# Seven half-size products a tile for the gate and up projections of a dense feed-forward

### What is the reference?

```python
D_FF = ((8 * D_MODEL // 3 + 255) // 256) * 256          # 2816

def swiglu(h, w_gate, w_up, w_down):
    return (jax.nn.silu(h @ w_gate) * (h @ w_up)) @ w_down

def second_block(x, ...):
    h = x
    ...
            h = h + retnet_gla_mixer(hn, ...)
            h = h + swiglu(rms_norm(h, norm_ffn_g[l]), ffn_w_gate[e], ffn_w_up[e], ffn_w_down[e])
        else:
            h = h + hgrn2_mixer(hn, ...)
            h = h + moe_swiglu(rms_norm(h, norm_ffn_g[l]), ...)
    return rms_norm(h, final_norm_g)
```

### What does the change do?

Per hidden tile, the tokens are cut in two halves of 512 and the contraction in two halves of four blocks; the two column blocks are gate and up. The product of these 2x2 blocks is made as seven products of four matmuls each, instead of eight (Strassen's scheme in Winograd's form). Four sums of token blocks (`s1` to `s4`, 4x512 a partition) are made once, the one `s3` over the place of its operand. Four sums of weight blocks (4x128 a partition) are made on VectorE for every tile, one of them in place. Every product goes to a PSUM bank of its own or to one that was freed within the tile; ScalarE copies the first out of PSUM, VectorE adds the seven up in seven additions, ScalarE takes silu twice from SBUF, and VectorE multiplies twice. The tiles of a pair are now i and i + 11, so that the two weight buffers serve the two halves of the hidden width.

The token sums need room: the mixer before stores the residual into DRAM chunk by chunk, the sums stand in its place, and it is fetched back as the loop ends, before the down projection adds into it.

```diff
+    s1, s2, s4 = A.at(2048, 4, 512), A.at(0, 4, 512), A.at(4096, 4, 512)
+    a11, a12, a21, a22 = xt[:, 0:4, 0:512], xt[:, 4:8, 0:512], xt[:, 0:4, 512:T], xt[:, 4:8, 512:T]
+    s3 = a21
+    t1, t2, t4 = (A.at(6144 + 512 * i, 4, P) for i in range(3))
+    p1, u2, u3, g0 = (A.at(47104 + 512 * i, 512) for i in range(4))
+    u1, g1 = p1, u3
     xs = [A.at(47104, D), A.at(48128, D)]
     ss, sq, rs = (g.small.at(NT * i, NT) for i in range(3))
-    UP = 2 * FF_T
+    PAIRS = FF_T // 2 - 1
+    N = 2 * PAIRS
...
-    sums = [(A.at(47104, 8, P), A.at(49152, K - 8, P)), (A.at(22016, 8, P), A.at(23040, K - 8, P))]
+    sums = [(xt[:, 6:8, 0:512].rearrange("p a (b t) -> p a b t", t=P), A.at(49152, K - 8, P)), (A.at(47104, 8, P), A.at(48128, K - 8, P))]
...
+            def fetch_x(t, sem):
+                sp.dma_start(g.x[:, t, :], g.x_dram[t * P:(t + 1) * P, :]).then_inc(sem, 16)
...
-                credit(sp, landed[b], 32)
+                load(1 + b * K, b)
             load_low(1, 1, 0, b11)
             load_low(1, 1, 1, b11)
-            with sp.Fori(1, FF_T // 2) as i:
+            with sp.Fori(2, FF_T // 2) as i:
                 for b in range(2):
-                    sp.wait_ge(mm, i * 4 + (2 * b - 2))
-                    load(i * 2 + b, b)
-            sp.wait_ge(mm, UP - 2)
+
+                    sp.wait_ge(pm, i * 14 + (7 * b - 21))
+                    load(i + b * K, b)
+            sp.wait_ge(pm, 7 * (N - 1))
             load_low(1, 1, 2, b11)
-            sp.wait_ge(mm, UP)
+            sp.wait_ge(g.x_away, 16 * NT)
+            sp.wait_ge(pm, 7 * (N - 1) + 2)
+            for t in (0, 1):
+                fetch_x(t, x_low)
+            sp.wait_ge(pm, 7 * (N - 1) + 5)
+            for t in (2, 3):
+                fetch_x(t, x_low)
+            sp.wait_ge(pm, 7 * N)
             sp.dma_start(high, quarter(2, 1)).then_inc(b21, 16)
+            for t in range(4, NT):
+                fetch_x(t, x_high)
...
+            def product(bank, left, right):
+                for k in range(4):
+                    last = nc.tensor.matmul(g.ps[:, bank, :], right[:, k, :], left[:, k, :], start=(k == 0), stop=(k == 3))
+                last.then_inc(pm, 1)
+
             with pe.Fori(1, FF_T // 2) as i:
                 for b in range(2):
-                    pe.wait_ge(landed[b], i * 32 + 32)
-                    for half in range(2):
-                        pe.wait_ge(hidden, i * 4 + (2 * b + half + 1))
-                        for a in range(2):
-                            for k in range(KD):
-                                last = nc.tensor.matmul(g.ps[:, 4 * b + 2 * half + a, :], buf[b][:, k, a * P:(a + 1) * P], xt[:, k, half * 512:(half + 1) * 512],
-                                                        start=(k == 0), stop=(k == KD - 1))
-                        last.then_inc(mm, 1)
+                    gate, rise = buf[b][:, :, 0:P], buf[b][:, :, P:2 * P]
+                    pe.wait_ge(landed[b], i * 32)
+                    pe.wait_ge(hidden, 2 * b + 2)
+
+                    pe.wait_ge(taken, i * 12 + (6 * b - 8))
+                    product(4 * b, a11, gate[:, 0:4, :])
+
+                    pe.wait_ge(taken, i * 12 + (6 * b - 7))
+                    pe.wait_ge(t_made, i * 4 + (2 * b - 3))
+                    product(4 * b + 1, s2, t2)
+
+                    pe.wait_ge(taken, i * 12 + (6 * b - 6))
+                    product(4 * b + 2, a12, gate[:, 4:8, :])
+                    if b == 0:
+                        pe.wait_ge(s_made, 1)
+                    product(4 * b + 3, s3, rise[:, 0:4, :])
+
+                    pe.wait_ge(p1_made, i * 2 + (b - 1))
+                    product(4 * b, s1, t1)
+
+                    pe.wait_ge(taken, i * 12 + (6 * b + 1))
+                    pe.wait_ge(t_made, i * 4 + (2 * b - 2))
+                    product(4 * b + 1, a22, t4)
+
+                    pe.wait_ge(taken, i * 12 + (6 * b + 2))
+                    product(4 * b + 2, s4, rise[:, 4:8, :])
...
-                    pe.wait_ge(hidden, UP + 2)
...
+                elif n == 0:
+                    pe.wait_ge(taken, 12 + 6 * (N - 1))
...
-            with act.Fori(0, FF_T // 2) as i:
-                for j in range(4):
-                    act.wait_ge(mm, i * 4 + (j + 1))
-                    act.wait_ge(hidden, i * 4 + (j + 1))
-                    nc.scalar.activation(tmp[:, j, :], g.ps[:, 2 * j, :], ACT.Silu).then_inc(silu, 1)
+            for j in range(4):
+                act.wait_ge(mm, j + 1)
+                nc.scalar.activation(tmp[:, j, :], g.ps[:, 2 * j, :], ACT.Silu).then_inc(silu, 1)
+            act.wait_ge(hidden, 4)
+            with act.Fori(1, FF_T // 2) as i:
+                for b in range(2):
+
+                    act.wait_ge(pm, i * 14 + (7 * b - 13))
+                    act.wait_ge(hid, i * 4 + (2 * b - 3))
+                    nc.scalar.activation(p1, g.ps[:, 4 * b, :], ACT.Copy).then_inc(p1_made, 1)
+
+                    act.wait_ge(taken, i * 12 + (6 * b + 2))
+                    nc.scalar.activation(g0, g0, ACT.Silu).then_inc(g0_silu, 1)
+
+                    act.wait_ge(taken, i * 12 + (6 * b + 5))
+                    nc.scalar.activation(g1, g1, ACT.Silu).then_inc(g1_silu, 1)
...
-            credit(dve, hidden, 4)
-
-            def up(i, j):
-                dve.wait_ge(silu, i * 4 + (j + 1))
-                row = h[:, ds(i * 2 + j // 2, 1), (j % 2) * 512:(j % 2 + 1) * 512] if not isinstance(i, int) else h[:, i * 2 + j // 2:i * 2 + j // 2 + 1, (j % 2) * 512:(j % 2 + 1) * 512]
-                V.tensor_tensor(row.rearrange("p a n -> p (a n)"), tmp[:, j, :], g.ps[:, 2 * j + 1, :], ALU.mult).then_inc(hidden, 1)
+
+            def up(j):
+                dve.wait_ge(silu, j + 1)
+                V.tensor_tensor(h[:, K * (j // 2), (j % 2) * 512:(j % 2 + 1) * 512], tmp[:, j, :], g.ps[:, 2 * j + 1, :], ALU.mult).then_inc(hidden, 1)
+
+            def weights_a(b):
+
+                V.tensor_tensor(t1, buf[b][:, 0:4, P:2 * P], buf[b][:, 0:4, 0:P], ALU.subtract)
+                dve.drain()
+                V.tensor_tensor(t2, buf[b][:, 4:8, P:2 * P], t1, ALU.subtract)
+                V.tensor_tensor(buf[b][:, 0:4, P:2 * P], buf[b][:, 4:8, P:2 * P], buf[b][:, 0:4, P:2 * P], ALU.subtract).then_inc(t_made, 1)
+
+            def weights_b(b):
+                dve.drain()
+                V.tensor_tensor(t4, buf[b][:, 4:8, 0:P], t2, ALU.subtract).then_inc(t_made, 1)
+
+            def take(i, b, then):
+
+                def bank(j):
+                    return g.ps[:, 4 * b + j, :]
+
+                def row(half):
+                    r = h[:, ds(i + b * K, 1), half * 512:(half + 1) * 512] if not isinstance(i, int) else h[:, i + b * K:i + b * K + 1, half * 512:(half + 1) * 512]
+                    return r.rearrange("p a n -> p (a n)")
+
+                dve.drain()
+                dve.wait_ge(p1_made, i * 2 + (b - 1))
+                dve.wait_ge(pm, i * 14 + (7 * b - 12))
+                V.tensor_tensor(u2, p1, bank(1), ALU.add).then_inc(taken, 1)
+                dve.wait_ge(pm, i * 14 + (7 * b - 11))
+                V.tensor_tensor(g0, p1, bank(2), ALU.add).then_inc(taken, 1)
+                dve.drain()
+                dve.wait_ge(pm, i * 14 + (7 * b - 10))
+                V.tensor_tensor(u3, u2, bank(3), ALU.add).then_inc(taken, 1)
+                dve.drain()
+                dve.wait_ge(pm, i * 14 + (7 * b - 9))
+                V.tensor_tensor(u1, u3, bank(0), ALU.add)
+                V.tensor_tensor(u2, u2, bank(0), ALU.add).then_inc(taken, 1)
+                if then is not None:
+                    dve.wait_ge(landed[1 - b], i * 32 + 32 * b)
+                    weights_a(1 - b)
+                dve.wait_ge(pm, i * 14 + (7 * b - 8))
+                V.tensor_tensor(g1, u3, bank(1), ALU.add).then_inc(taken, 1)
+                if then is not None:
+                    weights_b(1 - b)
+                else:
+                    dve.drain()
+                    sum_tokens(0, ((0, 8), (8, K - 1)))
+                dve.wait_ge(g1_silu, i * 2 + (b - 1))
+                V.tensor_tensor(row(1), g1, u1, ALU.mult).then_inc(hid, 1)
+                dve.wait_ge(pm, i * 14 + (7 * b - 7))
+                V.tensor_tensor(u2, u2, bank(2), ALU.add).then_inc(taken, 1)
+                dve.drain()
+                dve.wait_ge(g0_silu, i * 2 + (b - 1))
+                V.tensor_tensor(row(0), g0, u2, ALU.mult).then_inc(hid, 1)
...
+                dve.wait_ge(x_low, 64)
+                if m != 2:
+                    dve.wait_ge(x_high, 64)
...
-            with dve.Fori(0, FF_T // 2 - 1) as i:
-                for j in range(4):
-                    up(i, j)
-            last_pair = FF_T // 2 - 1
-            up(last_pair, 0)
-            up(last_pair, 1)
+            credit(dve, taken, 12)
+            credit(dve, hid, 2)
+            up(0)
+            dve.wait_ge(g.x_away, 16 * NT)
+            V.tensor_tensor(s1, a21, a22, ALU.add)
             dve.drain()
```

(50 more changed lines are left out.)

### What did one profiled run look like?

The page is one execution under the profiler, slowest core; times in us unless marked ns, Lnnn a source line. Parts: engine busy times, 40 slices in busy tenths (PEclk is TensorE's granted clock), DMA queues, the critical chain, the costliest instruction groups (busy, mean ns, idle before and its releaser), DMA issues. The chain is left out here.

```text
span 5534.1 us, 53368 instructions
## 1 busy us (share of the span) xinstructions
PE 5372.5 (97%) x21295; PEld 3630.3 (66%) x21295; DVE 1286.6 (23%) x2385; ACT 1037.4 (19%) x1823; POOL 67.4 (1%) x92
## 2 busy tenths in 40 slices
PE   8989999999999999999999799999999999999996
PEld 4445544455444444444666688888888888889996
DVE  3334422344000023311664200000000110010113
ACT  3511212233000000330443110101011111111011
POOL 0000000000000000000000000000000000000001
PEclk9999999999999999999999899999999999999998
DMA  5152023211111113333221445554645555464657
GB/s 192 38 210 79 12 91 106 106 38 41 46 38 38 38 63 120 128 114 118 73 73 50 155 136 173 159 149 147 175 144 155 163 167 167 146 188 148 186 163 247
DMA packets 676555, 661.12 MB, mean 119 GB/s; under 512 B 17079, under 2 KB 598714, under 8 KB 674362
## 3 DMA queue, kind: packets, MB, share of 16 engines
q1 hardware_dynamic: 653896, 606.62, 34.9%
q0 software_dynamic: 9680, 35.66, 1.7%
q10 hardware_dynamic: 12834, 16.82, 0.9%
HBM read 560.48 MB, written 98.57 MB: 119 GB/s over the span
## 5 line engine op out<-in xcount | busy, mean ns | idle before, releaser
L3485 PE MATMUL psum<-arena 128*128 128x272 f32 (+4 forms) x7168 | 1568.8, 382 | 6.9 <-issue 4.1
L3485 PEld LDWEIGHTS psum<-arena 128*128 128x128 f32 x7168 | 1362.3, 190 | 212.1 <-issue 8.9
L3501 PE MATMUL psum<-arena 128*128 128x272 f32 (+4 forms) x3584 | 798.9, 384 | 8.7 <-DMA arena<-in_moe_w_down 5.8
L3501 PEld LDWEIGHTS psum<-arena 128*128 128x128 f32 x3584 | 680.9, 191 | 108.9 <-DMA arena<-in_moe_w_down 6.1
L1359 PE MATMUL psum<-arena 128*128 128x512 f32 x1280 | 549.5, 592 | 0.0
L3367 DVE TENSOR_TENSOR arena<-arena,psum 128x512 f32 x224 | 154.0, 687 | 1422.3 <-ACT arena L3427 1422.3
L1359 PEld LDWEIGHTS psum<-arena 128*128 128x128 f32 x1280 | 243.2, 190 | 306.1 <-issue 306.1
L1737 PE MATMUL psum<-arena 128*128 128x512 f32 (+2 forms) x664 | 288.8, 593 | 1.9 <-PEq L99 1.9
L3427 ACT ACT_TABLE_LOAD x112 | 143.7, 1283 | 768.0 <-PE psum L3485 768.0
L1380 PE MATMUL psum<-arena 128*128 128x512 f32 x616 | 265.0, 592 | 0.0
L3427 ACT ACTIVATE arena<-psum 128x512 f32<-128x512 f32 x224 | 133.8, 597 | 573.7 <-PE psum L3485 572.4
(11 more groups left out here) (459 smaller groups left out, 4514.7 us busy)
## 6 DMA issues: line engine op xcount, KB each, us to landing
arena<-in_moe_w_gate SPq DMA_DIRECT2D x112, 1024.0 KB, 5.0
arena<-in_moe_w_up SPq DMA_DIRECT2D x112, 1024.0 KB, 7.5
arena<-in_moe_w_down SPq DMA_DIRECT2D x64, 1792.0 KB, 8.3
y_dram<-zeros SPq DMA_DIRECT2D x1, 22528.0 KB
arena<-in_c_w_in SPq DMA_DIRECT2D x8, 2048.0 KB, 9.6
arena<-in_ab_w_in SPq DMA_DIRECT2D x7, 2048.0 KB, 7.8
z_dram<-arena SPq DMA_DIRECT2D x52, 256.0 KB, 2.2
arena<-z_dram SPq DMA_DIRECT2D x8, 1664.0 KB, 6.8
```

The lines of the kernel that those rows point to most:

```text
L3485: last = nc.tensor.matmul(g.ps[:, 2 * f + a, 0:N], wup[b][:, k, a * 256 + f * P:a * 256 + (f + 1) * P], xt[:, k, 0:N], start=(k == 0), sto ...
L3501: last = nc.tensor.matmul(g.ps[:, 4 + b, 0:N], wdn[b][:, k, :], hid[:, k, 0:N], start=(k == 0), stop=(k == EF_T - 1))
```

### How long did it take before?

| | before |
|---|---|
| median of 3 runs | 5542.15 us (5533.84 to 5547.27) |
| the profiled execution's own time | 5535.94 us |
| its span in the trace | 5534.1 us |
| TensorE busy over the span | 5372.5 us (97%) |
| VectorE, ScalarE busy | 1286.6 us (23%), 1037.4 us (19%) |
| mean granted TensorE clock | 0.985 of full speed |
| the loop over gate and up (L1359) | 1451 to 2001 us of the span |
| the down projection (L1380) | 2001 to 2270 us |

### Faster or slower?

Run time went down by 1.2%.

| | before | after |
|---|---|---|
| median | 5542.66 us (4 runs, 5533.84 to 5547.27) | 5476.59 us (4 runs, 5467.15 to 5481.61) |
| ratio | | 0.988, 95% interval 0.9865 to 0.9896 |
| profiled execution's own time, its span | 5535.94 us, 5534.1 us | 5477.45 us, 5475.6 us |
| TensorE busy | 5372.5 us | 5317.9 us |
| VectorE busy, ScalarE busy | 1286.6 us, 1037.4 us | 1442.0 us, 1037.4 us |

The kernel is 66 us faster by the medians; by the interval, 58 to 75 us.

What follows compares the result with a forecast made beforehand. TensorE was taken to bound the loop over gate and up, never idle at full clock, so removed matmuls leave the time if other engines keep pace. 5542.15 - 68.7 + 4 = 5477 us, between 5464 and 5496 us.

Steps and rivals of the forecast that it cites:

- The main term: Loop over gate and up: 4 matmuls fewer per tile at 0.859 us, 3.43 us, over 20 tiles 68.7 us less.
- The step that the other engines keep pace: Loop, per 24.0 us tile: VectorE gains 8.5 us, ScalarE about 4.4 us; sums are ready before products need them.
- one size a little off: Loop, VectorE: six 512-element operations within SBUF per tile, each about half of 1.22 us, 3.7 us together.
- one term that was not there: Loop, ScalarE: one or two table loads of 1.28 us in each tile, within about 4.4 us.
- The strongest way to end slower: Loop: VectorE's 8.5 us exposed in each of 20 tiles adds 170 us, about 5643 us; any slower result 0.04.
- The allowance of 4 us: Loop's edges and semaphore waits before each product: 4 us added to the time.
- The residual's trip through DRAM: Storing and fetching the residual around the loop, 4 MB each way, meets nearly idle queues.

### Why was the prediction right?

The forecast was 5477 us, 66 us less; 5476.6 us were measured. The cause is 80 fewer matmuls, of 0.859 us each, on TensorE, which was busy without a gap in the loop over gate and up before the change and is after it.

The main term was 4 matmuls less in each of 20 tiles at the step of 0.859 us, 68.7 us. In the traces the loop went from 549.4 to 480.7 us, 68.7 us less, and the step stayed 0.859 us. With the seventh product issued a second time in every tile, and all else of the change kept, the loop was 549.3 us again and the kernel as long as before it (ratio 1.0, interval 0.9991 to 1.001).

The step that the other engines keep pace held, with one size a little off and one term that was not there. VectorE's operations within SBUF were taken as half of the 1024-element one, 0.61 us; their records take 0.69 us, so that its 13 operations a tile come to 8.9 us instead of 8.5. (Where one follows another without a wait their starts lie 0.59 to 0.61 us apart and the records overlap; the engine is busy for 75.12 us over 113 records in a stretch of the loop, or 8.6 us a tile.) The error could have been avoided with rows of the profile before: 1.218 us for 1024 elements and 2.284 us for 2048 leave 1.218 - 1.066 = 0.152 us that does not shrink with the size, and 0.533 + 0.152 = 0.685 us for 512. The Trainium skill, "VectorE: DVE Perf Modes", in the section on the trn2 errata, gives (N + 151) / 0.96 ns for a float32 addition of two tensors, 691 ns at N = 512; the trace agrees (684 to 693 ns). For ScalarE the forecast counted one or two table loads in each tile; the loop has none. Neither mattered, as both engines are busy for 36% and 8% of the loop.

The strongest way to end slower was that the chain of copy, additions, silu and weight sums does not overlap the products. It does overlap, and the runs show what that hangs on. In the changed kernel the weight sums that a tile needs first are ready over 6 us before TensorE loads them. With the sums moved to the end of the tile before, where a chain of 3.56 us has one product of 3.43 us to hide under, TensorE waited for VectorE in the loop and it grew by 9.2 us, 0.48 us a tile. With 6.8 us more work for VectorE in each tile, placed where it waits for a product, the loop stayed at 480.7 us. So it is the dates, not the share of busy time, that decide; and even the late placing exposed not the whole 8.5 us of VectorE's work but 0.48 us a tile. The chain outlasts the product by only 0.13 us of that: TensorE loads the sum as weights ahead of the matmul, and the load came 0.80 us late, behind a signal that follows one sum more than it needs.

The allowance of 4 us for the loop's edges and the waits before each product was not needed: the trace shows 0.0 us idle before the products, 27.5 us from the stage's first matmul to the loop in both kernels, and 275.8 and 275.9 us from the loop's end to the next stage. The residual's trip through DRAM, put alone into the kernel before, left it at 5544.0 us beside 5542.2 us (ratio 1.001, interval 1.0 to 1.0019), and neither the stage that stores it nor the one that fetches it grew by more than 0.1 us. That the medians fell by 66 us and the loop by 68.7 us is within the interval of 58 to 75 us; what the missing 2.6 us are, if anything, was not settled. That the forecast met the median to half a microsecond is luck: its allowance of 4 us was not needed, and four runs of the changed kernel lie between 5467.15 and 5481.61 us.

### What carries over to other kernels?

Where TensorE has no gap at full clock, seven products for eight can pay an eighth of its time (here 68.7 of 549.4 us), if the additions of a tile have later products to hide under; count that cover for each chain, from the event that starts it to the weight load that asks for it, which comes before its matmul, and to the instruction that carries the signal, rather than adding up busy shares. Make the next tile's operand sums as soon as the buffers that they overwrite are free, not at the tile's end. SBUF for the operand sums can be had by parking an idle tensor in DRAM, if it is fetched back while the last products run.

### What did the runs show of the hardware?

- Copy and silu take turns in the loop on ScalarE without a single table load, while the loop before, with silu alone, had 11 loads of 1.283 us, one an iteration. In the changed kernel four silus stand ahead of the loop and carry the load; that this is why is argued from the code, not tried. The Trainium skill, "ScalarE: Activation LUTs", in the section "Table sets: the hidden batching unit", says that cheap functions such as copy are in every set, and the trace agrees as far as silu's set goes: no load between copy and silu in 20 tiles.
- VectorE at 62% of the loop, reading the same SBUF as TensorE, did not lengthen a matmul, in a single run: the median record stayed 592 ns and the loop 480.7 us.
- With the weight sums placed late, the load that brings one into TensorE as weights was due some 0.6 us before the product ahead of it was done (estimates: 1708.08 us by the 0.43 us between loads, 1705.27 + 3.43 = 1708.70 us by the additions). It started 0.05 us after the end of the sum that gives the signal (1708.83, then 1708.88). In this trace an operand is wanted that much earlier than its matmul's place in the order tells.
- Two executions differed by 11.3 us before the first stage that the change touches. The same work (3559 and 3560 matmul records) kept TensorE busy for 999.5 and 1011.2 us; the mean granted clock, over stretches at its two levels of 2.4 and 1.2 GHz, was 0.98 and 0.97. It was lowest from 300 to 400 us, 0.90 and 0.86, where TensorE was busy for 85 of 100 us in both. That the clock is the reason is argued; no run sets it. One pair of spans is therefore a worse measure of a change of one per cent than the length of the loop that it acts on.
